# Splitting the last quarter of a projection around the state updates in the first recurrence head

**Trace summary.** One profiled execution on the slowest core, in us unless ns is written; L12 is line 12 of the kernel. 1 busy time (PEld: TensorE's weight loads), 2 busy tenths in 40 slices (PEclk: granted clock), 3 DMA queues, 4 the chain that ended last, 5 costly groups with the idle time before them and its releaser, 6 DMA issues. The chain is left out here.

```text
span 1456.5 us, 19136 instructions
## 1 busy us (share of the span) xinstructions
PE 1403.8 (96%) x7738; PEld 1172.0 (80%) x7738; DVE 898.6 (62%) x1187; ACT 646.3 (44%) x833; POOL 76.5 (5%) x71
## 2 busy tenths in 40 slices
PE   7999999998999999999999999997899999999998
PEld 5888778886888778888877889987788888877886
DVE  5510266656777577655563444246699999989665
ACT  5410222212343333333351111244588888888664
POOL 0000000000000000000000000002212222211000
PEclk9999999999999999999999999997899999999999
DMA  6200111014443621223344336413999999996231
GB/s 247 87 0 1 50 30 30 16 31 137 137 117 116 260 59 44 72 95 109 116 138 125 101 101 236 149 59 136 350 359 382 393 383 397 379 374 247 103 141 53
DMA packets 114089, 231.60 MB, mean 159 GB/s; under 512 B 13776, under 2 KB 73808, under 8 KB 99408
## 3 DMA queue, kind: packets, MB, share of 16 engines
q1 hardware_dynamic: 103456, 209.11, 40.6%
q0 software_dynamic: 9248, 16.80, 3.1%
q10 hardware_dynamic: 1296, 4.46, 0.8%
HBM read 200.97 MB, written 41.94 MB: 167 GB/s over the span
## 5 line engine op out<-in xcount | busy, mean ns | idle before, releaser
L1645 DVE TENSOR_TENSOR two_chunk_lo<-two_chunk_raw,two_hi 128x2048 fp32r<-128x2048 f32 x96 | 217.1, 2286 | 19.8 <-ACT two_hi L1641 19.7
L1641 ACT CAST two_hi<-two_chunk_raw 128x2048 fp32r<-128x2048 f32 x96 | 180.7, 1916 | 5.7 <-DMA two_chunk_raw<-w_e 5.2
L2854 PE MATMUL two_banks<-two_hi,two_xT_hi 128*128 128x512 f32 x256 | 104.3, 407 | 2.8 <-DVE two_xT_lo L2053 2.3
L2856 PE MATMUL two_banks<-two_hi,two_xT_lo 128*128 128x512 f32 x256 | 101.7, 397 | 0.0
L2855 PE MATMUL two_banks<-two_chunk_lo,two_xT_hi 128*128 128x512 f32 x256 | 101.5, 396 | 0.0
L1337 ACT CAST mix_w_hi<-mix_w_raw 128x512 fp32r<-128x512 f32 x72 | 44.7, 621 | 103.5 <-PE front_sums L1560 61.4
L2721 PE MATMUL two_banks<-mix_y_hi,mix_w_hi 128*128 128x512 f32 x192 | 76.1, 396 | 5.7 <-DVE mix_w_lo L1849 3.6
L435 PE MATMUL vals_sums<-vals_w_hi,mix_hT_hi 128*128 128x512 f32 x192 | 76.8, 400 | 1.9 <-DVE mix_hT_lo L378 1.9
L1446 DVE TENSOR_TENSOR mix_w_lo<-mix_w_raw,mix_w_hi 128x512 fp32r<-128x512 f32 x72 | 49.6, 689 | 46.7 <-ACT mix_w_hi L1337 46.2
L1558 PE MATMUL front_sums<-two_T_hi,mix_w_hi 128*128 128x512 f32 x192 | 75.4, 392 | 1.2 <-issue 1.2
L436 PE MATMUL vals_sums<-vals_w_lo,mix_hT_hi 128*128 128x512 f32 x192 | 76.0, 396 | 0.0
(11 more groups left out here) (351 smaller groups left out, 3371.5 us busy)
## 6 DMA issues: line engine op xcount, KB each, us to landing
two_chunk_raw<-w_e SPq DMA_DIRECT2D x102, 1024.0 KB, 16.4
mix_w_raw<-w_in SPq DMA_DIRECT2D x44, 512.0 KB, 3.8
quarter_sums<-two_T_buf_lo SPq DMA_DIRECT2D x32, 256.0 KB, 2.4
sigs<-two_staged SPq DMA_DIRECT2D x8, 1024.0 KB, 5.0
two_sig<-sigs SPq DMA_DIRECT2D x16, 512.0 KB, 4.5
two_r<-results SPq DMA_DIRECT2D x16, 512.0 KB, 4.8
vals_w_raw<-w_in SPq DMA_DIRECT2D x12, 512.0 KB, 8.1
heads_values<-x SPq DMA_DIRECT2D x8, 512.0 KB, 10.5
```

Source lines behind the costliest of these rows:

```text
L1641: self.nc.scalar.copy(self.high(n)[:], self.raw(n)[:]).then_inc(self.hi_ok, 1)
L1645: self.nc.vector.tensor_tensor(self.low(n)[:], self.raw(n)[:], self.high(n)[:].bitcast(F32), ALU.subtract).then_inc(self.lo_ok, 1)
L2854: nc.tensor.matmul(sums, xT_hi[u][:, k, :], hi[:, cols], start=(k == 0), stop=False)
L2856: mm = nc.tensor.matmul(sums, xT_lo[u][:, k, :], hi[:, cols], start=False, stop=(k == last))
```

**Starting point.**

| what | value |
|---|---|
| median of three runs | 1456.87 us (1456.23 to 1457.78) |
| profiled execution, its own time | 1458.36 us |
| span of that execution | 1456.5 us |
| mean granted TensorE clock | 0.982 |
| TensorE busy | 1403.8 us, 96% of the span |
| VectorE busy | 898.6 us, 62% |
| ScalarE busy | 646.3 us, 44% |

**Computes.**

```python
def hgrn2_mix(q, f_logit, i, g, lb, norm_g):
    ...
    def step(state, inp):                      # one chunk of 64 tokens
        q_, k_, lf, v_ = inp
        b = jnp.cumsum(lf, axis=2)
        ...
        scores = jnp.einsum('bhtk,bhsk,bhtsk->bhts', q_, k_, decay)
        o = (jnp.einsum('bhts,bhsv->bhtv', scores, v_)
             + jnp.einsum('bhtk,bhkv->bhtv', q_ * jnp.exp(b), state))
        b_last = b[:, :, -1, :]
        new_state = (jnp.exp(b_last)[..., None] * state
                     + jnp.einsum('bhsk,bhsv->bhkv', k_ * jnp.exp(b_last[:, :, None, :] - b), v_))
        return new_state, o
```

**Modification.** In head 0 alone, the piece that stood whole between keys and updates (second half of the columns, contraction steps 4 to 7) is cut in two. Contraction steps 4 and 5 (six matmuls) stay before the updates, and steps 6 and 7 (six matmuls) come between updates and outputs. The signal that the query projection is done goes with the last of them. The order in heads 1 to 3 stays as it was.

```diff
-            def piece(i, u, n):
+            def piece(i, u, n, steps=(0, 1, 2, 3)):
...
-                if n == 0:
+                if n == 0 and steps[0] == 0:
...
-                for k in range(4 * part, 4 * part + 4):
+                for k in [4 * part + step for step in steps]:
...
-                if n == len(PIECES) - 1:
+                if n == len(PIECES) - 1 and steps[-1] == 3:
                     mm.then_inc(projected, 1)
...
                 keys(i, 0)
                 keys(i, 1)
-                next_piece(early + 6)
+                if early:
+                    piece(1, 1, 3, (0, 1))
+                else:
+                    next_piece(6)
                 updates(i, 0)
                 updates(i, 1)
-                next_piece(early + 7)
+                if early:
+                    piece(1, 1, 3, (2, 3))
+                else:
+                    next_piece(7)
                 output(i, 0)
                 output(i, 1)
```

**After the run.** The kernel needs nearly the same time, 0.21% less.

| | before | after |
|---|---|---|
| median, thirteen runs of each | 1456.23 us (1454.38 to 1458.77) | 1452.89 us (1450.47 to 1457.09) |
| ratio after to before | | 0.9979, 95% interval 0.9970 to 0.9989 |
| profiled execution, its own time | 1458.36 us | 1452.56 us |
| span of the profiled execution | 1456.5 us | 1450.7 us |
| mean granted TensorE clock in it | 0.982 | 0.985 |

The changed kernel is about 0.2% faster: 3.1 us by the ratio, 1.6 to 4.4 us by its interval.

What follows compares the result with a forecast made beforehand. The prediction took TensorE to set the time where the change acts, its one idle stretch there being the 2.34 us wait for VectorE's state chain. 1456.87 less 2.25 us gave 1454.6 us, range 1453.4 to 1456.4.

Steps and rivals of the forecast that it cites:

- The updates start after six matmuls instead of twelve, 1.36 us earlier: Head 0: updates start near 205.65 instead of 207.01, and the state chain's eighth step ends near 209.89 instead of 211.25.
- The other six matmuls fill the wait, and about 0.9 us of it is left: Head 0, ahead of the outputs: the six end near 209.1, first outputs start near 210.04; the wait was 2.34 us.
- Behind so short a wait the clock does not fall: Head 0's outputs: no clock fall, second outputs end near 214.8, 2.25 us earlier; with the fall, only 1.36 gained.
- The later end of the projection holds up nothing: Before head 1's scores: projection some 2 us later, yet query gate and queries end near 213.9, ahead of scores at 214.8.
- The sum: 1456.87 less 2.25, and a range of 1453.4 to 1456.4: Whole kernel: head 0's gain of 2.25 us taken from 1456.87 gives 1454.6 us; chance of within 0.2% 0.77.
- The way to a slower time, by two more falls in later stages: Shifted stages behind head 0: two clock falls of about 1.5 us, gain lost, give 1459.9 us; chance of slower 0.05.

**Why the prediction was right in head 0 and too high in the sum.**

The main cause of the measured gain: the state chain starts earlier and TensorE's clock no longer falls behind the wait, together 2.32 us between head 0's first key transpose and head 1's first scores (13.74 us before, 11.42 after; 13.55 and 11.43 in a second pair of traces). The gain by the times was 3.1 us (1.6 to 4.4) in the first comparison and 2.0 us (0.1 to 3.8) in a second one of the same two kernels; 2.3 us lies in both.

- **The updates start after six matmuls instead of twelve, 1.36 us earlier.** Right. The chain of states started 4.91 us behind the first key transpose before and 3.55 after, 1.36 less. With all twelve matmuls behind the updates it started 2.49 us behind it, and the time from that transpose to head 1's first scores shrank further, to 10.36 us: head 0's time follows the start of the chain.
- **The other six matmuls fill the wait, and about 0.9 us of it is left.** Right but for the size: 0.74 us was left, and the second outputs waited 0.54 us for the last state.
- **Behind so short a wait the clock does not fall.** Right: the granted clock is 1.00 where it was 0.58, the 64 output matmuls take four times 1.09 us, and no fall came in any of the four traces with a wait of 0.74 or 0.75 us at this place. What this alone is worth was measured by filling the wait with matmuls of no use and leaving the chain where it was: from head 0's first key transpose to head 1's first scores it was 12.78 us, 0.96 less than in the first trace of before and 0.77 less than in the second. So of the 2.32 us of the first pair of traces, 0.96 are the clock and 1.36 the earlier chain. The Trainium skill, "TensorE: Matmul & The Clock Gate", section "HAM oscillation — how this bites in real kernels", tells how a wait between groups of matmuls puts TensorE back to half clock. The waits in its example, for DMA, last 3 to 5 us; here a shorter one, 2.34 us ahead of the outputs, was enough in all three traces that have it, with 0.58 granted in the 3.3 us behind it in the first.
- **The later end of the projection holds up nothing.** Right: the query gate ends at 209.17 us and the first queries at 212.60, 0.96 us ahead of the scores at 213.56.
- **The sum: 1456.87 less 2.25, and a range of 1453.4 to 1456.4.** This step failed. The 2.25 was right for head 0 (2.32), but the median of 1452.89 us is 1.7 us under the forecast, and the range allowed only 1.2. Two terms of the sum were wrong. First, the base: 1456.87 was the median of three runs, and over thirteen runs the kernel before has 1456.23, 0.64 lower. In two further sets, each of over twenty runs on one chip, its median was 1454.58 and 1457.93 us. Second, the sum put everything behind head 1's first scores at nothing, as if the remaining 1239 us were fixed. The medians hold 1.0 us more than base and head 0 explain. In two traces of the kernel before the rest took 1239.5 and 1238.2 us, in two of the changed kernel 1237.2 and 1238.0, and with other edits in head 0 alone 1236.0 to 1241.5. Part of this is the clock: a 2.21 us wait ahead of the gate's first transposes, some 265 us behind head 0, left a mean clock of 0.91 over 20 us in both traces of before and 1.00 in both of the changed kernel, and from these transposes to the next stage's first products it was 26.0 us with the fall and 24.6 without. Another part is not: the experts took 295.6 to 298.1 us with the clock at 1.00. The first pair of traces, 5.8 us apart, had 1.17 us from ahead of the change, 2.32 from the change and 2.3 behind it, so that less than half of that difference is the change.
- **The way to a slower time, by two more falls in later stages.** It named later falls of the clock as what can move the time, and the first pair of traces has them the other way round: a fall in the retention heads was shorter and the gate's was absent.

Whether the 0.8 us between 3.1 and 2.3 belong to the change is not settled. For it: with about 1.4 us of added work behind head 0 the old kernel was no slower (0.9994, 0.9983 to 1.0005), its gate showed no fall, and its mean clock over all runs was 0.9833 against 0.9820 without the work. Against it: in the second comparison of the changed kernel with the old one the mean clock rose from 0.9834 to 0.9840, and head 0's own fall is worth more than that (an estimate from its row: 0.42 of the clock lost over 3.3 us is 0.001 of 1456 us). With the changed kernel's later stages put back by 2.5 us the gate's fall returned in the trace and the kernel was at 0.9992 (0.9981 to 1.0003) of before; with all twelve matmuls behind the updates, 1.06 us less in head 0 than with the split, it was at 0.9988 (0.9974 to 1.0002), against 0.9986 with the split. Intervals of 1.5 us and more to each side can't tell 0.8 us from none, and the two comparisons of the same kernels differ by more than that.

**What to carry to other kernels.**

Before an engine waits at the end of a dependent chain, look at what stands ahead of the chain's start: independent work there delays the chain, and behind it the same work fills the wait, so that a move alone gained twice here, from the chain and from the clock. The Trainium skill, "Perfetto Trace Analysis", section "Matmul Optimizations", asks for matmuls issued back to back because TensorE's power follows its use; the filled wait here agrees, with 0.8 to 1.0 us gained by matmuls of no use alone. For a change worth 0.2% trust the stretch that it touches, measured between two markers of the same trace, more than whole times, and give the whole time a range as wide as the rest of the program moves by itself.

**What the hardware showed that was not expected.**

- A wait of the same length and place is not always followed by a fall of the granted clock: at the gate, 2.21 us of idle TensorE in every trace, the mean clock over the same 20 us was 0.91 in four traces (two of the kernel before, that with the filled wait, that of the changed kernel put back in time) and 1.00 in four (two of the changed kernel, that with all twelve matmuls behind the updates, that of the kernel before put later). The 2.34 us wait in head 0 was followed by one in all three traces that have it.
- Behind the head-0 wait the slow stretch began at different places: the first two output groups took 1.51 and 1.97 us in one trace and 1.98 and 1.58 in another, and from the first key transpose to head 1's first scores it was 13.74 and then 13.55 us, with the same 2.34 us wait.
- A whole kernel also moves where the clock does not: the same 296 us of expert work, at a granted clock of 1.00 in all eight traces, took 295.6 to 298.1 us. The cause stays open.
- With 1.4 us of work added behind head 0 the old kernel was no slower (ratio 0.9994, 0.9983 to 1.0005).
